# Output projection of a hybrid decoder block: where TensorE's instruction stream holds the transposes of a normed tile

### What is the reference?

```python
y = jnp.concatenate([rmsnorm(y_ssm, g_ssm_out[l]), rmsnorm(y_att, g_attn_out[l])], axis=-1)
x = x + gt1 * (y @ w_out[l])                      # output projection, this stage
h = rmsnorm(x, g_ffn[l]) * (1.0 + sc2) + sh2      # normed tile, this stage
f = (jax.nn.silu(h @ w_gate[l]) * (h @ w_up[l])) @ w_down[l]   # feed-forward stage
x = x + gt2 * f
return rmsnorm(x, g_final)
```

### What was edited?

The turn of a normed tile is taken from behind block 3 of the tile after it and put behind block 1 of the second tile after it. The turn of tile 6, which so has no tile left to stand in, is put behind the last block, ahead of that of tile 7. The other engines' instructions are unchanged.

```diff
@@ -1639,8 +1639,9 @@
                         mm = pe.matmul(ps[2 * (n % 3) + half], lhsT=yT[:, ct, tt * 128:(tt + 1) * 128], rhs=wo[ct // 4][:, ct % 4, 512 * dc:512 * dc + 512],
                                        start=(ct % 8 == 0), stop=(ct % 8 == 7))
                     mm.then_inc(done, 1)
-                if dc == 3 and tt > 0:
-                    h_turn(tt - 1)
+                if dc == 1 and tt > 1:
+                    h_turn(tt - 2)
+            h_turn(6)
             h_turn(7)
```

### Where does the old version spend its time?

How to read it: one execution, slowest core, us unless ns; L and a number is a source line. 1 busy time by engine, 2 the same in 40 slices (tenths; PEclk the granted TensorE clock), 3 DMA queues, 4 the chain that set the end, 5 groups by cost and what they waited for, 6 DMA issues and landing times.

```text
span 2204.8 us, 28971 instructions; the slowest of 8 cores (2176.9 to 2204.8 us)
## 1 busy us (share of the span) xinstructions
PE 1812.0 (82%) x10320; PEld 872.2 (40%) x10320; DVE 844.5 (38%) x1544; ACT 595.0 (27%) x995; POOL 354.4 (16%) x396
## 2 busy tenths in 40 slices
PE   1415889999699787764478889999999999999997
PEld 0103435454245443332234334444444444444443
DVE  5637747787665425434146610000011111022034
ACT  1106635552256532342333310000000000010013
POOL 1000133331122222211134410000000000100100
PEclk8657999999899988886689989999999999999999
DMA  9995389872686857856784299555555553734646
GB/s 191 173 145 180 102 130 133 135 118 68 111 119 101 121 116 127 151 112 120 158 191 131 80 148 130 77 77 76 77 77 76 72 82 86 149 89 64 93 65 153
DMA packets 268141, 253.79 MB, mean 115 GB/s; under 512 B 78016, under 2 KB 244416, under 8 KB 260320
## 3 DMA queue, kind: packets, MB, share of 16 engines
q0 software_dynamic: 211232, 154.42, 49.9%
q1 hardware_dynamic: 56768, 97.52, 15.4%
HBM read 358.09 MB, written 33.91 MB: 178 GB/s over the span
## 4 chain that ended last, share of the span: by engine, by line
PE 63%; DMA 14%; DVE 10%; issue 5%; ACT 3%; POOL 2%; SPq 1%; DVEq 0%; POOLq 0%; ACTq 0%
PE ps L1815 28%; PE ps L1819 14%; DMA wbig<-w_mod 7%; PE ps L1290 5%; PE ps L841 4%; PE ps L1639 3%; PE ps L174 2%; PE ps L831 2%; DMA yT<-xb 2%; DMA Ush<-ud 2%; DMA vgd<-vgsh 1%; DVE yT L695 1%; POOL Ush L1086 1%; DMA kqT<-pos 1%; DVE Pt L774 1%
## 5 line engine op out<-in xcount | busy, mean ns | idle before, releaser
L1815 PE MATMUL ps<-yT,hT 128*128 128x512 bf16 x2816 | 610.3, 380 | 1.6 <-ACTq L141 1.6
L1815 PEld LDWEIGHTS ps<-yT,hT 128*128 128x128 bf16 x2816 | 276.0, 98 | 335.6 <-issue 4.9
L1754 DVE TENSOR_TENSOR actT<-ps,sg 128x512 bf16<-128x512 f32 x88 | 60.9, 692 | 554.0 <-PE ps L1815 554.0
L1819 PE MATMUL ps<-yT,actT 128*128 128x512 bf16 x992 | 217.0, 379 | 0.0
L1733 ACT ACTIVATE sg<-ps 128x512 f32<-128x512 f32 x88 | 52.5, 597 | 547.7 <-PE ps L1815 547.7
L841 PE MATMUL ps<-hT,wkqs 128*128 128x512 bf16 x768 | 175.3, 382 | 2.2 <-DVE mrow L182 1.9
L1819 PEld LDWEIGHTS ps<-yT,actT 128*128 128x128 bf16 x992 | 97.1, 98 | 117.0
L1290 PE MATMUL ps<-hT,wkqs 128*128 128x512 bf16 x512 | 123.6, 404 | 1.4 <-ACTq L141 1.4
L831 PE MATMUL ps<-wbig,hT 128*128 128x512 bf16 x512 | 119.3, 393 | 1.9 <-ACT V L488 1.9
L433 POOL TENSOR_TENSOR spare<-spare,sinT 128x512 f32<-128x512 f32 x48 | 60.9, 1269 | 335.6 <-ACT spare L504 335.6
L915 PE MATMUL ps<-hT 128*128 128x512 bf16 x128 | 45.4, 532 | 81.6 <-DMA hT<-w_mod 81.6
(11 more groups left out here) (297 smaller groups left out, 2336.7 us busy)
## 6 DMA issues: line engine op xcount, KB each, us to landing
wbig<-w_mod POOLq DMA_DIRECT2D x16, 2048.0 KB, 20.0
hT<-w_gate POOLq DMA_DIRECT2D x22, 1024.0 KB, 9.5
hT<-w_up POOLq DMA_DIRECT2D x22, 1024.0 KB, 13.6
hT<-w_mod POOLq DMA_DIRECT2D x8, 2048.0 KB, 33.6
yT<-w_down POOLq DMA_DIRECT2D x31, 512.0 KB, 7.5
wkqs<-w_in POOLq DMA_DIRECT2D x24, 512.0 KB, 12.9
cgd<-yT SPq DMA_DIRECT2D x64, 132.0 KB, 4.0
ctab<-cgd SPq DMA_DIRECT2D x8, 1056.0 KB, 7.8
```

The lines of the kernel that those rows point to most:

```text
L1815: mm = pe.matmul(ps[bank], lhsT=wt[:, kt, f2 * 128:(f2 + 1) * 128], rhs=h2T[:, kt, tsl], start=(kt == 0), stop=(kt == KT - 1))
L1819: return pe.matmul(ps[tt], lhsT=actT[:, 4 * fb + fi, tt * 128:(tt + 1) * 128], rhs=wdslot(11 * dc + fb)[:, fi, :], start=(fb == 0 and fi = ...
```

### How fast was the old version?

| | |
|---|---|
| time, median of 3 runs | 2201.27 us (2201.07 to 2201.39) |
| profiled execution, own time | 2206.46 us |
| its span, slowest core (core 0) | 2204.8 us |
| spans of the eight cores | 2176.9 to 2204.8 us |
| PE busy | 1812.0 us, 82% |
| DVE, ACT, POOL busy | 844.5, 595.0, 354.4 us |
| output projection, PE's first block to its last turn, core 0 | 1120.3 to 1276.5 us |

### What was expected?

TensorE was taken to set the output projection's pace, idling once a tile: 14.7 us of waits plus a 1.05 us turn, at most 15.8, less some 0.8 for the next loop, gives 2201.3 - 15.0 = 2186.3 us, range 2182.5 to 2192.

### Faster or slower?

The edit saved 0.62% of the run time.

| | before | after | ratio, 95% interval |
|---|---|---|---|
| first comparison, median | 2201.33 us | 2187.15 us | 0.9938 [0.9912, 0.9963] |
| second comparison, median | 2204.31 us | 2185.77 us | 0.9917 [0.9903, 0.9932] |
| profiled execution, own time | 2206.46 us | 2192.4 us | |
| its span, slowest core | 2204.8 us (core 0) | 2190.7 us (core 2) | |

The change makes the kernel faster, by 14.2 us in the first comparison (interval 8 to 19 us) and 18.5 us in the second (15.0 to 21.4 us). Some executions of either kernel run several per cent longer, at a lower granted clock on one die; the ratios leave these out, so they differ a little from the ratio of the medians.

The account below looks back on a forecast made before the run.

Parts of the forecast that it names:

- TensorE's wait for the normed tile: Output projection: TensorE idles 2.4 us ahead of each of the last two turns until VectorE writes hb; the change removes this.
- Only what lies ahead of the second block of the last tile (block 29) counts: End of the output projection: from block 29's product (1254.64) a chain runs on without TensorE, so only earlier savings count.
- the tail: End of the output projection: chain on VectorE, GpSimd and ScalarE from block 29's product; TensorE's last wait there is 9.9 us.
- Putting the transposes of tiles 6 and 7 together at the end: End of the output projection: claimed to cost nothing, since the input of these transposes comes late in either order.
- The waits of six turns: Output projection, ahead of block 29: 27.0 - 9.9 - 2.4 = 14.7 us of TensorE waits, claimed as gained.
- TensorE's own time: Output projection: TensorE's need per tile once the wait is gone, put at 17.23 - 2.36 = 14.87 us.
- One turn fewer ahead of block 29: Output projection: five turns instead of six precede block 29's product, saving 1.05 us, for 15.8 us at most.
- The next limit is close: Output projection: loop of product, last addition, square, accumulator read and scaling, about 14.9 us a tile; some 0.8 us taken off.
- The feed-forward stage could lose clock behind a denser stage: Feed-forward stage: granted clock falling 3% would lose 24 us against 15 gained, giving 2210 us; chance of slower 0.02.

### Why was the prediction right, and where its terms were off?

The prediction was that TensorE's wait for the normed tile disappears and that some 15 us go with it (2186.3 us, range 2182.5 to 2192.0). Measured were 2187.15 us and, in a second comparison, 2185.77 us. The mechanism was right. That the time came out within 1 us is in part luck, as the terms below show: on the core whose rows were summed (core 0) the part of the stage that the sum is about gained 16.5 us, not 15.0 us.

**The main cause: TensorE stood still once a tile, in the middle of its instruction stream, for a tile that VectorE had not written yet.** The stage works on 8 tiles of 128 tokens, in 4 blocks each, numbered 0 to 31. The transposes of a normed tile stood behind the last block of the next tile, where VectorE finished writing it 2.4 us too late, and matmuls that needed nothing of it stood behind them. A place two blocks later takes the wait away: a tile went from 17.23 to 14.76 us. Three runs show that it is this wait. With the transposes one block earlier (3.45 us) the wait grew from 2.4 to 5.8 us a tile and the kernel took 2234.5 us. With TensorE's order untouched and VectorE's addition moved up, the wait fell to 1.09 us and a tile to 15.96 us, half of what the change gives per tile, and the time to 0.9955 [0.9941, 0.9969] of before. With the transposes only one block later than before the wait was gone, but for 1.1 us once on five cores, and the time, 2186.5 us, was that of the change.

**Only what lies ahead of the second block of the last tile (block 29) counts; the tail and the feed-forward stage move up whole:** right. From VectorE's product of block 29 to the first feed-forward matmul it took 23.3 to 23.9 us before and 23.3 to 23.7 us after, and the feed-forward stage 926 to 927 us in both. Putting the transposes of tiles 6 and 7 together at the end cost nothing: both wait for VectorE there, 4.9 and 9.0 us.

**The waits of six turns (a turn is the transposes of one tile), 14.7 us, are gained:** right, and the size is right in part by chance. The six tiles from the product of block 5 to that of block 29 gained 17.23 - 14.76 = 2.47 us each, 14.8 us. But the 14.7 us held a first wait of 2.89 us whose excess over 2.36 us lengthened no tile, since that turn began 9.0 us after VectorE's product of a tile's second block, as the later ones did. And TensorE's own time was put at 17.23 - 2.36 = 14.87 us a tile, where without a wait the turns stand 14.70 us apart.

**One turn fewer ahead of block 29, 1.05 us, so 15.8 us at most:** wrong in both halves. The six tiles gave 16.5 us on core 0, which was the slowest before, and up to 18.2 us on others (105.0 to 106.7 us against 88.5 us), more than the stated most. The term that was missing is the clock. Before, every core ran one or two of the six tiles partly at the lower granted clock: 3.4 to 6.8 us at 0.5, for a tile of 18.6 to 19.7 us in place of 17.23. On core 0 that tile took 18.91 us, 1.7 us more, half of its 3.4 us at 0.5. After, these tiles ran at 1.0 on all eight cores. The sum is 14.8 + 1.7 = 16.5 us. The rows of before showed it: behind the first turn, which waited 2.89 us, the matmuls stand 0.43 us apart from 1160.3 to 1163.3 us, where they otherwise stand 0.22 us apart. That the waits bring the clock down is shown by the run with the longer waits, where 34 to 41 us of these tiles were at 0.5, against none in the kernel without waits. The turn that moved out gave nothing of its own, since TensorE is no longer what sets the pace: with the transposes one block later only, it stands ahead of block 29 again, and the six tiles still took 88.5 us.

**The next limit is close, a loop of 14.9 us, for which 0.8 us is taken off:** right in kind, small error in size. The loop runs from VectorE's product of a tile's second block through the norm of the tile before, the last product of the tile, GpSimd's addition and ScalarE's square to the scaling that the next product needs. It measured 14.76 us, and TensorE alone would take 14.70 us. With one matmul of 16 left out the six tiles still took 88.5 us, and with the loop shortened by 1.61 us as well a tile fell by 1.61 us, for three tiles or more, until TensorE's 13.84 us took over. So the loop sets the pace after the change. TensorE itself went from the end of block 5 to the end of block 29 in 87.35 us, on each of the six cores with all its matmuls in the trace, against 88.5 us for the products. So the loop costs 1.2 us: the 0.9 us of the moved turn, and 0.06 us in each of five tiles.

**The feed-forward stage could lose clock behind a denser stage** (the way to a slower kernel): did not happen; its 926 us stand on both sides.

The six tiles gained 16.5 to 18.2 us, and the first comparison 14.2 us, with an interval of 8 to 19 us that holds both. In the profiled pair the stage of the slowest core fell from 157.8 to 140.4 us, 17.4 us, but it began at 1123.9 us and not at 1120.3 us, 3.6 us later, behind stages whose instructions are the same. The trace of that execution shows something that no other profiled one does: ahead of the stage, four of its cores ran at a granted clock of 0.81 for 91 to 160 us, the slowest core for 97 us between 888 and 1016 us. In the six further profiled executions, all with the same stages ahead and none with such a stretch, the stage began at 1112.4 to 1119.6 us on the slowest core. So the late start belongs at least in part to that one execution and not to the change; the wandering of 7 us that is left was not looked into. The second comparison gave 18.5 us, with an interval of 15.0 to 21.4 us that holds what the tiles gained.

### What carries over to other kernels?

An engine that runs in program order pays for a wait with everything that stands behind it. Where it stops once a period for another engine's result while independent work stands behind, let it ask later: the place only has to be later by more than the wait is long (here one block of 3.45 us for a wait of 2.4 us), and the buffers must hold the result that long. Before summing such a gain, look at the clock behind the waits (here TensorE ran at half its clock for 3.4 us or more behind some of them) and write down the next loop: here 14.76 us against TensorE's 14.70 us, so a further trim of TensorE alone gave nothing.

### What did the runs show of the hardware that was not expected?

- Longer waits went with more time at the low granted clock. In the kernel before, the first turn waited 2.9 to 4.6 us, and 3.4 to 6.8 us at 0.5 followed it on every core; of the 40 later waits of 2.4 us (five on each core) three were followed by another 3.4 us at 0.5. Waits of 5.8 us in every tile went with 34 to 41 us at 0.5 out of 136 to 138 us, on all eight cores, and 3.45 us more of wait cost 5.2 us a tile. Where VectorE's addition was moved up, a first wait of 3.3 us was followed by 3.4 to 6.8 us at 0.5 on six cores, and waits of 1.1 us by none. Without waits there was none either.
- GpSimd's 128x512 addition took 1.27 us, but 3.19 us where it began just behind the start of VectorE's 2.29 us addition of two SBUF tiles, and 1.59 us beside the same addition cut to 0.68 us: it took longer by about as much as VectorE's instruction still ran (by the profile's spans, which are rough for GpSimd). The "GPSIMD Engine Reference" of the Trainium skill (Specifications) names this sharing of the SBUF interfaces with VectorE instructions that have two SBUF inputs; these rows agree.
- Reversely, VectorE's 128x2048 scaling took 3.31 us where a GpSimd addition had begun 0.1 us before it, and 2.35 us in the tail without one. This scaling lies in the loop that sets the pace, so 1 us a tile may be there to gain; no run tried it.
